# Attention with its weights combined six chunks behind the scores, paired maxima and another factor chain

## The chip, the cores and the metric

The kernel runs on the 8 cores of one Trainium2 chip. Each core holds the whole input sequence up to its own 256 tokens and computes the output of these 256. The metric is the device time of the slowest core in microseconds (us), the median of several runs. In the profile PE is TensorE, PEld its weight loads, DVE is VectorE, ACT is ScalarE, POOL is GpSimd and SP is the engine that issues DMAs.

## What is computed

A decoder block with two branches, a gated DeltaNet and a differential attention, merged by gates, then an output projection and a residual. The change lies in the attention:

```python
def diff_attention(q, k, v, lam):
    ...
        s = jnp.einsum('bqhcd,bkhcd->bhcqk', q_blk, k)
        ...
        p = jax.nn.softmax(jnp.where(causal, s, NEG_INF), axis=-1)
        attn = p[:, :, 0] - lam * p[:, :, 1]
        return jnp.einsum('bhqk,bkhe->bqhe', attn, v)
```

There are 4 heads, each with two components `c` of 64 columns, 2048 keys, and values 128 wide. The output of a head is normalised over its 128 values and multiplied by a gate.

## The kernel before

The program is a row of phases: projections, DeltaNet, attention (`phase_attention`) and output (`phase_output`), one behind the other, with a barrier between them. In the attention phase a **block** is 128 queries of one head; a core has 8 of them (`STEPS`), two per head, and the two blocks of a head are a **group**. A block's 2048 (or 1920) keys are cut in 4 **chunks** of 512 (the last may be 384). So there are 32 chunks (`CU`), numbered through.

The work of a chunk is a pipeline over all engines:

- TensorE, `scores`: for each of the two components a product of queries and keys, a bias, and a low-order product, into a slot of `psS` with two slots (`S_RING`). On the diagonal chunk there is a mask product as well.
- VectorE, `maxima`: the negated row maximum of each component's chunk, `negm`.
- ScalarE, `exps`: exp(score - chunk maximum) into `E`, and the row sum of it into `l`. `E` has a slot for each of 3 blocks (`EBUF`).
- The **factor chain** of a block, once all of its maxima are there: `M` (maximum over chunks), `d` = M - chunk maximum, ScalarE's `f` = exp(d), `fl` = f*l, `L` (sum over chunks), `rL` = 1/L, `rc` = rL times (1, -lambda), `F` = f*rc. `F` is what each chunk's exponentials must be multiplied with.
- GpSimd, `scale`: component 0 of the chunk times its `F`. VectorE, `combine`: plus component 1 times its `F`.
- TensorE `transpose`, ScalarE `evacuate`, TensorE `values`: the combined weights are transposed in `psA`, copied to `aT`, and multiplied with the values into `psO`.
- After a block's last values, VectorE's `block_out` copies it to `oacc`. After a group: `clamp` (VectorE), `squares` (ScalarE), `mean` (VectorE, with `fits`), `rstd` (GpSimd, a power), `normalise` (VectorE: `fits` and `oacc`), `out_transpose` (TensorE), `gate` (VectorE), `out_hi` (ScalarE), `out_lo` (GpSimd).

The order on every engine is that of one list, `turns`. A turn has a main chunk (scores and exponentials) and a tail chunk (scale, combine, transpose). Before the change the tail is the same chunk of the block two blocks earlier (`LAG = 2`), thus 8 chunks behind; turns 0 to 7 have no tail (the **head** of the phase) and turns 32 to 39 no main chunk (the **drain**). Steps of the factor chain are handed out by

```python
            turn["factor_after_max"], due = due[:1], due[1:]
        if turn["tail"] is not None and turn["tail"] < CU:
            turn["factor_after_combine"], due = due[:1], due[1:]
```

so one stands behind a turn's maxima and one behind its combine, and in the drain, without maxima, one behind each combine; those still due at a block's end follow the last combine. The steps of a group are placed by the tail: `GROUP_TURN` says how many turns behind `block_out` each stands. All waits are semaphores: GpSimd's `scale` of a block's first chunk waits for `F`, and all four then run back to back.

## Time and profile before

| | us |
|---|---|
| median of 3 runs | 896.38 |
| all runs | 892.47, 896.38, 930.99 |
| profiled execution, its own time | 894.09 |
| its span, the slowest core (4) | 892.3 |
| spans of the 8 cores | 880.9 to 892.3 |
| granted TensorE clock, means of the cores | 0.924 to 0.940 |

The time is what the device reports for an execution; the span goes from the first to the last instruction of the slowest core, and the difference lies around it. The profile is of core 4, and times in it are counted from the start of its span. The attention phase begins there at about 716 us, its first maximum is at 718.64, and it ends at about 834.5.

### The profile page before, as it was taken

How to read it: one execution, taken by the hardware profiler on the slowest of the kernel's cores; microseconds unless marked ns; L12 is line 12 of the kernel's file. 1: busy time of each engine (PE TensorE's matmuls, PEld its weight loads, DVE VectorE, ACT ScalarE, POOL GpSimd, SP SyncE). 2: the span in 40 equal slices, each digit the busy share in tenths (PEclk: the TensorE clock that was granted, in tenths of full speed). 3: DMA queues.
4: the chain of work that ended last, by engine and by line, in shares of the span. 5: the costliest groups of instructions: out<-in, count | busy, mean ns of one | idle time of the engine just before them, and what ended most of it. 6: DMA issues, size and time to landing. Idle time of an engine off the chain costs nothing. (4 is left out here: it accounts for less than half of the span.)

```text
span 892.3 us, 14203 instructions; the slowest of 8 cores (880.9 to 892.3 us)
## 1 busy us (share of the span) xinstructions
PE 789.6 (88%) x5546; PEld 700.1 (78%) x5546; DVE 517.6 (58%) x1067; ACT 354.5 (40%) x773; POOL 163.2 (18%) x163
## 2 busy tenths in 40 slices
PE   4899999999689999999999989748879779986598
PEld 3899988888568888888888878748779747776596
DVE  3545534334436777554545452996935668996681
ACT  4646432223223343333323345433333456663440
POOL 1000003722201111100000026301000124344320
PEclk9999999999979999999999999956957888998699
DMA  7634433332442336445444359002117969330351
GB/s 193 222 107 123 81 82 96 95 95 74 111 100 59 92 80 145 128 106 138 126 106 127 95 142 234 8 3 48 48 50 147 229 142 275 76 102 7 116 167 48
DMA packets 132706, 98.64 MB, mean 111 GB/s; under 512 B 14240, under 2 KB 120736, under 8 KB 132512
## 3 DMA queue, kind: packets, MB, share of 16 engines
q1 hardware_dynamic: 132640, 97.74, 42.3%
q8 instruction: 44, 0.72, 0.4%
q14 instruction: 22, 0.18, 0.1%
HBM read 70.98 MB, written 26.74 MB: 110 GB/s over the span
## 5 line engine op out<-in xcount | busy, mean ns | idle before, releaser
L58 PE MATMUL ap_ps<-ap_w_hi,h_hi 128*128 128x260 f32 (+1 forms) x400 | 133.0, 333 | 7.1 <-DVE ap_w_lo L425 5.6
L60 PE MATMUL ap_ps<-ap_w_hi,h_lo 128*128 128x260 f32 (+1 forms) x400 | 130.1, 325 | 0.0
L59 PE MATMUL ap_ps<-ap_w_lo,h_hi 128*128 128x260 f32 (+1 forms) x400 | 129.6, 324 | 0.0
L764 DVE SCALAR_TENSOR_TENSOR cp_acc<-cp_ps,taps,cp_acc 128x512 f32<-128x512 f32 (+2 forms) x96 | 72.0, 750 | 71.9 <-ACT cp_acc L700 69.7
L58 PE MATMUL cp_ps<-h_hi,cp_kv_hi 128*128 128x512 f32 x256 | 102.1, 399 | 5.3 <-DVE cp_kv_lo L753 5.3
L59 PE MATMUL cp_ps<-h_lo,cp_kv_hi 128*128 128x512 f32 x256 | 100.9, 394 | 0.0
L60 PE MATMUL cp_ps<-h_hi,cp_kv_lo 128*128 128x512 f32 x256 | 100.8, 394 | 0.0
L58 PEld LDWEIGHTS ap_ps<-ap_w_hi,h_hi 128*128 128x128 f32 x400 | 76.0, 190 | 14.0 <-DVE ap_w_lo L425 6.4
L60 PEld LDWEIGHTS ap_ps<-ap_w_hi,h_lo 128*128 128x128 f32 x400 | 75.9, 190 | 6.4
L59 PEld LDWEIGHTS ap_ps<-ap_w_lo,h_hi 128*128 128x128 f32 x400 | 76.0, 190 | 5.9
L58 PE MATMUL cp_ps_own<-h_hi,cp_own_hi 128*128 128x256 f32 (+1 forms) x224 | 65.5, 292 | 3.4 <-DVE cp_own_lo L753 3.4
L59 PE MATMUL cp_ps_own<-h_lo,cp_own_hi 128*128 128x256 f32 (+1 forms) x224 | 63.2, 282 | 0.0
L60 PE MATMUL cp_ps_own<-h_hi,cp_own_lo 128*128 128x256 f32 (+1 forms) x224 | 63.2, 282 | 0.0
L58 PEld LDWEIGHTS cp_ps<-h_hi,cp_kv_hi 128*128 128x128 f32 x256 | 48.8, 191 | 14.9 <-DVE cp_kv_lo L753 5.6
L700 ACT ACTIVATE cp_acc<-cp_ps,taps 128x512 f32<-128x512 f32 x32 | 22.0, 687 | 91.4 <-PE cp_ps L60 91.4
L60 PEld LDWEIGHTS cp_ps<-h_hi,cp_kv_lo 128*128 128x128 f32 x256 | 48.6, 190 | 10.5
L59 PEld LDWEIGHTS cp_ps<-h_lo,cp_kv_hi 128*128 128x128 f32 x256 | 48.8, 191 | 9.3
L708 ACT ACTIVATE cp_silu<-cp_acc 128x512 f32<-128x512 f32 (+1 forms) x36 | 21.9, 608 | 84.2 <-DVE cp_acc L764 84.2
L1625 ACT ACTIVATE at_E<-at_psS,at_negm 128x512 f32<-128x512 f32 (+1 forms) x64 | 42.5, 672 | 12.9 <-DVE at_negm L1681 12.8
L344 POOL TENSOR_TENSOR ap_rs<-ap_ss,minus_half 128x8 f32<-128x8 f32 x18 | 29.5, 1638 | 96.9 <-DVE ap_ss L481 96.9
L58 PEld LDWEIGHTS cp_ps_own<-h_hi,cp_own_hi 128*128 128x128 f32 x224 | 42.6, 190 | 4.3 <-DVE cp_own_lo L753 4.3
L1681 DVE TENSOR_REDUCE at_negm<-at_psS 128x1 f32<-128x512 f32 (+1 forms) x64 | 40.5, 664 | 8.5 <-PE at_psS L1797 8.2
(263 smaller groups left out, 1798.4 us busy)
## 6 DMA issues: line engine op xcount, KB each, us to landing
w_stage<-in_w_in SPq DMA_DIRECT2D x48, 512.0 KB, 5.4
ap_x_ring<-in_x SPq DMA_DIRECT2D x16, 512.0 KB, 4.6
k_s<-ap_x_ring SPq DMA_DIRECT2D x32, 256.0 KB, 2.8
a_s<-cp_out_t SPq DMA_DIRECT2D x32, 256.0 KB, 3.3
early_keys<-k_s SPq DMA_DIRECT2D x12, 512.0 KB, 22.7
v_s<-ap_v_out SPq DMA_DIRECT2D x16, 256.0 KB, 2.8
dl_K<-a_s SPq DMA_DIRECT2D x16, 256.0 KB, 5.9
dl_V<-a_s SPq DMA_DIRECT2D x16, 256.0 KB, 5.3
```

The lines of the kernel that those rows point to most:

```text
L58: nc.tensor.matmul(out, w_hi, x_hi, start=first, stop=False)
L59: nc.tensor.matmul(out, w_hi, x_lo, start=False, stop=False)
L60: return nc.tensor.matmul(out, w_lo, x_hi, start=False, stop=last)
L344: nc.gpsimd.tensor_tensor(rs[:, m % 2], ss[:, m % 2], k.minus_half[:, 0:2 * HEADS], ALU.pow).then_inc(s_rs, 1)
L700: nc.scalar.activation(acc[:, v % 2, 0:turn.width], bank(turn), ACT.Copy, scale=taps[:, tap_tile(turn), TAPS - 1:TAPS]).then_inc(s_tap3, 1)
L708: nc.scalar.activation(silu[:, v % 2, 0:turn.width], acc[:, v % 2, 0:turn.width], ACT.Silu).then_inc(s_silu, 1)
L764: nc.vector.scalar_tensor_tensor(part, bank(turn, back, start), taps[:, tap_tile(turn), TAPS - 1 - back:TAPS - back], part, ALU.mult, ALU. ...
L1625: nc.scalar.activation(E[:, b % EBUF, comp, c * NB:c * NB + width(b, c)], psS[:, x % S_RING, comp, 0:width(b, c)], ACT.Exp, bias=negm[:, b ...
L1681: nc.vector.tensor_reduce(negm[:, b % EBUF, comp, c:c + 1], psS[:, x % S_RING, comp, 0:width(b, c)], AX_X, ALU.max, negate=True).then_inc( ...
```

## The change

The lag is counted in chunks: the tail is six chunks behind the main chunk, for all turns. `EBUF` stays 3. Turns 0 to 5 have no tail, turns 32 to 37 no main chunk. The two maxima of a chunk are one reduction over both components, which waits for both scores, and the exponentials wait for it. `d` is gone: ScalarE forms `f` from the chunk maximum with `M` as its bias, one instruction per component. `rc` and `F` are replaced by `F0` and `F1`, each multiplying four numbers with scalars of a partition; the scaling waits for `F0`, the first combine of a block for `F1`. In the drain two factor steps stand ahead of a combine and one behind it.

```diff
--- before.py
+++ after.py
@@ -1444,8 +1444,8 @@
 
     GB = OT
     STEPS = HEADS * GB
-    LAG = 2
-    EBUF = LAG + 1
+    LAG = 6
+    EBUF = 3
     head = lambda b: b // GB
     blk = lambda b: TT - OT + b % GB
     chunks = lambda b: blk(b) // 4 + 1
@@ -1460,11 +1460,11 @@
 
 
     turns = []
-    for b in range(STEPS + LAG):
-        n_main, n_tail = (chunks(b) if b < STEPS else 0), (chunks(b - LAG) if b >= LAG else 0)
-        for c in range(max(n_main, n_tail)):
-            turns.append(dict(main=cu(b, c) if c < n_main else None, tail=cu(b - LAG, c) if c < n_tail else None,
-                              step=b, begins=c == 0, ends=c == max(n_main, n_tail) - 1, out=None, group={}))
+    per = chunks(0)
+    assert all(chunks(b) == per for b in range(STEPS))
+    for t in range(CU + LAG):
+        turns.append(dict(main=t if t < CU else None, tail=t - LAG if t >= LAG else None, step=t // per,
+                          begins=t % per == 0, ends=t % per == per - 1, out=None, group={}))
     for y in range(CU, CU + 10):
         turns.append(dict(main=None, tail=y, step=None, begins=False, ends=False, out=None, group={}))
 
@@ -1473,13 +1473,15 @@
     for turn in turns:
         turn["factor_after_max"], turn["factor_after_combine"] = [], []
         if turn["begins"] and 1 <= turn["step"] <= STEPS:
-            due = [(name, turn["step"] - 1) for name in ("fl", "L", "rL", "rc", "F")]
+            due = [(name, turn["step"] - 1) for name in ("fl", "L", "rL", "F0", "F1")]
         if turn["main"] is not None:
             b, c = CHUNKS[turn["main"]]
             if c == chunks(b) - 1:
-                due += [("M", b), ("d", b)]
+                due += [("M", b)]
             turn["factor_after_max"], due = due[:1], due[1:]
-        if turn["tail"] is not None and turn["tail"] < CU:
+        else:
+            turn["factor_after_max"], due = due[:2], due[2:]
+        if turn["step"] is not None:
             turn["factor_after_combine"], due = due[:1], due[1:]
         if turn["ends"]:
             turn["factor_after_combine"] += due
@@ -1494,7 +1496,7 @@
         if b % GB == GB - 1:
             for name, late in GROUP_TURN.items():
                 turns[i + late]["group"][name] = b // GB
-    FC = Steps(("M", "d", "fl", "L", "rL", "rc", "F"))
+    FC = Steps(("M", "fl", "L", "rL", "F0", "F1"))
     KEY_DMAS, QUERY_DMAS = 2, 8
 
 
@@ -1512,8 +1514,8 @@
         Z = sb("Z", [P, 2, GB, P])
         E = sb("E", [P, EBUF, 2, SEQ])
         aT = sb("aT", [P, W_RING, 4, P])
-        negm, l, d, f, fl, F = (sb(n, [P, EBUF, 2, 4]) for n in ("negm", "l", "d", "f", "fl", "F"))
-        M, L, rL, rc = (sb(n, [P, EBUF, 2]) for n in ("M", "L", "rL", "rc"))
+        negm, l, f, fl, F = (sb(n, [P, EBUF, 2, 4]) for n in ("negm", "l", "f", "fl", "F"))
+        M, L, rL = (sb(n, [P, EBUF, 2]) for n in ("M", "L", "rL"))
         oacc, sq, oz = sb("oacc", [P, G_RING, GB, HEAD]), sb("sq", [P, GB, HEAD]), sb("oz", [P, GB, P])
         o_hi, o_lo = (lambda g: k.ahead.o[:, g, 0, :]), (lambda g: k.ahead.o[:, g, 1, :])
         ss, r, fits = sb("ss", [P, GB]), sb("r", [P, GB]), sb("fits", [P, GB])
@@ -1581,7 +1583,7 @@
                 b, c = CHUNKS[y]
                 s, cols = b % EBUF, slice(c * NB, c * NB + width(b, c))
                 if c == 0:
-                    pool.wait_ge(s_fc, FC.after(b, "F"))
+                    pool.wait_ge(s_fc, FC.after(b, "F0"))
                 nc.gpsimd.tensor_tensor(E[:, s, 0, cols], E[:, s, 0, cols], F[:, s, 0, c:c + 1].to_broadcast([P, width(b, c)]),
                                         ALU.mult).then_inc(s_sc, 1)
 
@@ -1612,16 +1614,17 @@
                 nc.scalar.activation(lam_s[:, :], lam_s[:, :], ACT.Exp).then_inc(s_lamx, 1)
 
             def factor_exp(b):
-                act.wait_ge(s_fc, FC.after(b, "d"))
+                act.wait_ge(s_fc, FC.after(b, "M"))
                 n, s = chunks(b), b % EBUF
-                nc.scalar.activation(f[:, s, :, 0:n], d[:, s, :, 0:n], ACT.Exp).then_inc(s_f, 1)
+                for comp in range(2):
+                    nc.scalar.activation(f[:, s, comp, 0:n], negm[:, s, comp, 0:n], ACT.Exp, bias=M[:, s, comp:comp + 1], scale=-1.0).then_inc(s_f, 1)
 
             def exps(x):
                 b, c = CHUNKS[x]
                 if c == 0:
                     act.wait_ge(s_tr, 1 + cu(max(b - EBUF + 1, 0), 0))
+                act.wait_ge(s_mx, x + 1)
                 for comp in range(2):
-                    act.wait_ge(s_mx, 2 * (x) + comp + 1)
                     nc.scalar.activation(E[:, b % EBUF, comp, c * NB:c * NB + width(b, c)], psS[:, x % S_RING, comp, 0:width(b, c)],
                                                 ACT.Exp, bias=negm[:, b % EBUF, comp, c:c + 1], accum_out=l[:, b % EBUF, comp, c:c + 1]).then_inc(s_ex, 1)
 
@@ -1662,36 +1665,31 @@
                 dve.wait_ge(s_lam, 1)
                 nc.vector.tensor_reduce(lam_s[:, :], lam_p[:, :, :], AX_X, ALU.add).then_inc(s_lam, 1)
                 nc.vector.tensor_scalar(danw[:, :], danw[:, :], 1.0 - LAMBDA_INIT, None, ALU.mult).then_inc(s_lam, 1)
-                nc.vector.memset(coef[:, 0:1], 1.0).then_inc(s_lam, 1)
 
             def lambda_weight():
 
                 dve.wait_ge(s_lamx, 1)
                 nc.vector.tensor_tensor(coef[:, 1:2], lam_s[:, 1:2], lam_s[:, 0:1], ALU.subtract).then_inc(s_lam, 1)
+                dve.wait_ge(s_lam, 4)
+                nc.vector.tensor_scalar(coef[:, 1:2], coef[:, 1:2], -LAMBDA_INIT, None, ALU.add).then_inc(s_lam, 1)
                 dve.wait_ge(s_lam, 5)
-                nc.vector.tensor_scalar(coef[:, 1:2], coef[:, 1:2], -LAMBDA_INIT, None, ALU.add).then_inc(s_lam, 1)
-                dve.wait_ge(s_lam, 6)
 
             dve.sem_inc(s_os, O_RING)
             dve.sem_inc(s_oz, 1)
             def maxima(x):
                 b, c = CHUNKS[x]
-                for comp in range(2):
-                    dve.wait_ge(s_S, 2 * (x) + comp + 1)
-                    nc.vector.tensor_reduce(negm[:, b % EBUF, comp, c:c + 1], psS[:, x % S_RING, comp, 0:width(b, c)], AX_X,
-                                            ALU.max, negate=True).then_inc(s_mx, 1)
+                dve.wait_ge(s_S, 2 * (x + 1))
+                nc.vector.tensor_reduce(negm[:, b % EBUF, :, c], psS[:, x % S_RING, :, 0:width(b, c)], AX_X,
+                                        ALU.max, negate=True).then_inc(s_mx, 1)
 
             def factor_step(name, b):
                 s, n, p = b % EBUF, chunks(b), b
                 wide = lambda ap: ap[:, s, :, None].to_broadcast([P, 2, n])
                 if name == "M":
-                    dve.wait_ge(s_mx, 2 * (cu(b + 1, 0)))
+                    dve.wait_ge(s_mx, cu(b + 1, 0))
                     nc.vector.tensor_reduce(M[:, s, :], negm[:, s, :, 0:n], AX_X, ALU.min).then_inc(s_fc, 1)
-                if name == "d":
-                    dve.wait_ge(s_fc, FC.after(p, "M"))
-                    nc.vector.tensor_tensor(d[:, s, :, 0:n], wide(M), negm[:, s, :, 0:n], ALU.subtract).then_inc(s_fc, 1)
                 if name == "fl":
-                    dve.wait_ge(s_f, p + 1)
+                    dve.wait_ge(s_f, 2 * (p + 1))
                     dve.wait_ge(s_ex, 2 * (S_RING + cu(b + 1, 0)))
                     nc.vector.tensor_tensor(fl[:, s, :, 0:n], f[:, s, :, 0:n], l[:, s, :, 0:n], ALU.mult).then_inc(s_fc, 1)
                 if name == "L":
@@ -1700,17 +1698,18 @@
                 if name == "rL":
                     dve.wait_ge(s_fc, FC.after(p, "L"))
                     nc.vector.reciprocal(rL[:, s, :], L[:, s, :]).then_inc(s_fc, 1)
-                if name == "rc":
+                if name == "F0":
                     dve.wait_ge(s_fc, FC.after(p, "rL"))
-                    nc.vector.tensor_tensor(rc[:, s, :], rL[:, s, :], coef[:, :], ALU.mult).then_inc(s_fc, 1)
-                if name == "F":
-                    dve.wait_ge(s_fc, FC.after(p, "rc"))
-                    nc.vector.tensor_tensor(F[:, s, :, 0:n], f[:, s, :, 0:n], wide(rc), ALU.mult).then_inc(s_fc, 1)
+                    nc.vector.tensor_scalar(F[:, s, 0, 0:n], f[:, s, 0, 0:n], rL[:, s, 0:1], None, ALU.mult).then_inc(s_fc, 1)
+                if name == "F1":
+                    nc.vector.tensor_scalar(F[:, s, 1, 0:n], f[:, s, 1, 0:n], rL[:, s, 1:2], coef[:, 1:2], ALU.mult, ALU.mult).then_inc(s_fc, 1)
 
             def combine(y):
                 b, c = CHUNKS[y]
                 s, cols = b % EBUF, slice(c * NB, c * NB + width(b, c))
                 dve.wait_ge(s_sc, y + 1)
+                if c == 0:
+                    dve.wait_ge(s_fc, FC.after(b, "F1"))
                 nc.vector.scalar_tensor_tensor(E[:, s, 0, cols], E[:, s, 1, cols], F[:, s, 1, c:c + 1], E[:, s, 0, cols],
                                                ALU.mult, ALU.add).then_inc(s_cb, 1)
```

How it moves the instructions of VectorE: first, the head of the phase, around the first combine (the `SCALAR_TENSOR_TENSOR` on `at_E`). Before:

```order
L1705 TENSOR_TENSOR at_rc<-at_rL,at_coef 128x2
L1708 TENSOR_TENSOR at_F<-at_f,at_rc 128x8
L1689 TENSOR_REDUCE at_M<-at_negm 128x2
L1692 TENSOR_TENSOR at_d<-at_M,at_negm 128x8
L1681 TENSOR_REDUCE at_negm<-at_psS 128x1 x2
L1696 TENSOR_TENSOR at_fl<-at_f,at_l 128x8
L1714 SCALAR_TENSOR_TENSOR at_E<-at_E,at_F 128x512
```

Now:

```order
L1682 TENSOR_REDUCE at_negm<-at_psS 128x2
L1700 RECIPROCAL at_rL<-at_L 128x2
L1703 TENSOR_SCALAR at_F<-at_f,at_rL 128x4
L1682 TENSOR_REDUCE at_negm<-at_psS 128x2
L1705 TENSOR_SCALAR at_F<-at_f,at_rL,at_coef 128x4
L1713 SCALAR_TENSOR_TENSOR at_E<-at_E,at_F 128x512
L1682 TENSOR_REDUCE at_negm<-at_psS 128x2
L1690 TENSOR_REDUCE at_M<-at_negm 128x2
```

The first combine has come forward by two maxima, and `M` and `d` of the next block no longer stand between `F` and it.

Second, the end of a group, from the maxima behind `mean` on. Before:

```order
L1681 TENSOR_REDUCE at_negm<-at_psS 128x1 x2
L1702 RECIPROCAL at_rL<-at_L 128x2
L1714 SCALAR_TENSOR_TENSOR at_E<-at_E,at_F 128x512
L1705 TENSOR_TENSOR at_rc<-at_rL,at_coef 128x2
L1722 COPY at_oacc<-at_psO 128x128
L1681 TENSOR_REDUCE at_negm<-at_psS 128x1 x2
L1708 TENSOR_TENSOR at_F<-at_f,at_rc 128x8
L1714 SCALAR_TENSOR_TENSOR at_E<-at_E,at_F 128x512
L1742 TENSOR_TENSOR at_fits<-at_fits,at_r 128x2
L1744 TENSOR_TENSOR at_oacc<-at_oacc,at_fits 128x256
L1681 TENSOR_REDUCE at_negm<-at_psS 128x1 x2
L1689 TENSOR_REDUCE at_M<-at_negm 128x2
```

Now:

```order
L1736 TENSOR_SCALAR at_ss<-at_ss 128x2
L1682 TENSOR_REDUCE at_negm<-at_psS 128x2
L1690 TENSOR_REDUCE at_M<-at_negm 128x2
L1713 SCALAR_TENSOR_TENSOR at_E<-at_E,at_F 128x512
L1721 COPY at_oacc<-at_psO 128x128
L1682 TENSOR_REDUCE at_negm<-at_psS 128x2
L1694 TENSOR_TENSOR at_fl<-at_f,at_l 128x8
L1713 SCALAR_TENSOR_TENSOR at_E<-at_E,at_F 128x512
L1697 TENSOR_REDUCE at_L<-at_fl 128x2
L1741 TENSOR_TENSOR at_fits<-at_fits,at_r 128x2
L1743 TENSOR_TENSOR at_oacc<-at_oacc,at_fits 128x256
L1682 TENSOR_REDUCE at_negm<-at_psS 128x2
```

`fits` and `oacc` (the normalisation) stood one turn behind `F`; now they stand in the turn between `L` and `rL`, ahead of `F0`.

Third, the drain, up to the first combine of the last block (the row behind `F` and `F1`, or behind the one on 384 columns). Before:

```order
L1696 TENSOR_TENSOR at_fl<-at_f,at_l 128x8
L1751 SCALAR_TENSOR_TENSOR at_oz<-at_psT,at_danw,at_Z 128x256
L1714 SCALAR_TENSOR_TENSOR at_E<-at_E,at_F 128x512
L1699 TENSOR_REDUCE at_L<-at_fl 128x2
L1722 COPY at_oacc<-at_psO 128x128
L1714 SCALAR_TENSOR_TENSOR at_E<-at_E,at_F 128x512
L1702 RECIPROCAL at_rL<-at_L 128x2
L1726 TENSOR_SCALAR at_sq<-at_oacc 128x256
L1714 SCALAR_TENSOR_TENSOR at_E<-at_E,at_F 128x384
L1705 TENSOR_TENSOR at_rc<-at_rL,at_coef 128x2
L1708 TENSOR_TENSOR at_F<-at_f,at_rc 128x8
L1714 SCALAR_TENSOR_TENSOR at_E<-at_E,at_F 128x512
```

Now:

```order
L1690 TENSOR_REDUCE at_M<-at_negm 128x2
L1713 SCALAR_TENSOR_TENSOR at_E<-at_E,at_F 128x512
L1721 COPY at_oacc<-at_psO 128x128
L1694 TENSOR_TENSOR at_fl<-at_f,at_l 128x8
L1697 TENSOR_REDUCE at_L<-at_fl 128x2
L1713 SCALAR_TENSOR_TENSOR at_E<-at_E,at_F 128x512
L1700 RECIPROCAL at_rL<-at_L 128x2
L1725 TENSOR_SCALAR at_sq<-at_oacc 128x256
L1703 TENSOR_SCALAR at_F<-at_f,at_rL 128x4
L1705 TENSOR_SCALAR at_F<-at_f,at_rL,at_coef 128x4
L1713 SCALAR_TENSOR_TENSOR at_E<-at_E,at_F 128x384
L1713 SCALAR_TENSOR_TENSOR at_E<-at_E,at_F 128x512
```

Between `fl` and the last factor there were three combines, and now there is one.

## Rows read from the trace of the kernel before

**Rows 1.** The page: each engine's busy time, share of the span, instructions
```profile
PE 789.6 (88%) x5546; PEld 700.1 (78%) x5546; DVE 517.6 (58%) x1067; ACT 354.5 (40%) x773; POOL 163.2 (18%) x163
```

**Rows 2.** Stretches of the attention phase: busy time by engine, granted clock, DMA
```profile
718.64:733.70 15.06, 14.82 (x59) 8.21 (x58) 12.80 (x32) 11.54 (x34) 0.99 (x1) 0.87 0.82 168
733.70:804.88 71.18, 64.21 (x409) 50.85 (x407) 63.14 (x131) 46.14 (x124) 31.04 (x29) 0.95 0.56 150
804.88:834.50 29.62, 18.05 (x119) 16.68 (x119) 15.31 (x39) 8.78 (x19) 9.85 (x11) 0.84 0.02 5
```

**Rows 3.** The same view, two stretches of full turns
```profile
748.70:770.40 21.70, 21.70 (x149) 17.78 (x149) 18.45 (x42) 16.34 (x45) 6.19 (x5) 1.00 0.77 180
770.40:804.88 34.48, 30.22 (x202) 23.98 (x200) 31.56 (x65) 21.32 (x57) 17.23 (x16) 1.00 0.23 66
```

**Rows 4.** Timeline, VectorE, turns 4 to 8: start, us, operation
```profile
726.86 1.28 DVE L1681 TENSOR_REDUCE at_negm<-at_psS 128x1 f32<-128x512 f32 x2
729.47 1.39 DVE L1681 TENSOR_REDUCE at_negm<-at_psS 128x1 f32<-128x512 f32 x2
732.73 1.04 DVE L1692 TENSOR_TENSOR at_d<-at_M,at_negm 128x8 f32<-128x8 f32 x1
734.90 0.88 DVE L1696 TENSOR_TENSOR at_fl<-at_f,at_l 128x8 f32<-128x8 f32 x1
735.70 1.39 DVE L1714 SCALAR_TENSOR_TENSOR at_E<-at_E,at_F 128x512 f32<-128x512 f32 x1
```

**Rows 5.** TensorE's waits, 737 to 802 (sum, times, longest), and one wait by timeline
```profile
PE at_psA L1804 <- DVE at_E L1714: 6.5, 5, 2.7
728.47 0.50 PE L1793 MATMUL at_psS<-early_keys,early_q 128*128 128x512 f32 x1 [0.24 <-ACT at_E L1625]
```

**Rows 6.** Operations by tile: shortest/median/longest ns, first and last start
```profile
L1692 DVE TENSOR_TENSOR at_d<-at_M,at_negm x8: 158/164/1044, 726.8 to 806.9; 128x8 f32<-128x8 f32 x8
L1714 DVE SCALAR_TENSOR_TENSOR at_E<-at_E,at_F x32: 607/744/1509, 735.7 to 823.4; 128x512 f32<-128x512 f32 x28, 128x384 f32<-128x384 f32 x4
L1625 ACT ACTIVATE at_E<-at_psS,at_negm x64: 571/686/704, 719.4 to 806.3; 128x512 f32<-128x512 f32 x56, 128x384 f32<-128x384 f32 x8
L1705 DVE TENSOR_TENSOR at_rc<-at_rL,at_coef x8: 146/150/993, 732.3 to 815.1; 128x2 f32<-128x2 f32 x8
L1742 DVE TENSOR_TENSOR at_fits<-at_fits,at_r x4: 147/576/993, 777.4 to 831.3; 128x2 f32<-128x2 f32 x4
L1744 DVE TENSOR_TENSOR at_oacc<-at_oacc,at_fits x4: 424/827/1228, 778.5 to 831.5; 128x256 f32<-128x256 f32 x4
L1726 DVE TENSOR_SCALAR at_sq<-at_oacc x4: 266/710/1128, 765.5 to 828.9; 128x256 f32<-128x256 f32 x4
```

**Rows 7.** Timeline, VectorE: the combine of chunk 13
```profile
772.95 1.51 DVE L1714 SCALAR_TENSOR_TENSOR at_E<-at_E,at_F 128x512 f32<-128x512 f32 x1 [0.56 <-POOL at_E L1585]
```

**Rows 8.** Timeline, VectorE, drain: last maxima, combines 28 and 31
```profile
804.88 1.27 DVE L1681 TENSOR_REDUCE at_negm<-at_psS 128x1 f32<-128x512 f32 x2
816.59 0.75 DVE L1714 SCALAR_TENSOR_TENSOR at_E<-at_E,at_F 128x512 f32<-128x512 f32 x1 [1.16 <-POOL at_E L1585]
823.37 0.74 DVE L1714 SCALAR_TENSOR_TENSOR at_E<-at_E,at_F 128x512 f32<-128x512 f32 x1
```

**Rows 9.** Timeline, ScalarE, drain
```profile
807.12 0.21 ACT L1617 ACTIVATE at_f<-at_d 128x8 f32<-128x8 f32 x1
810.83 0.41 ACT L1640 ACTIVATE ahead_o<-at_oz 128x256 fp32r<-128x256 f32 x1
```

**Rows 10.** Timeline, GpSimd, drain
```profile
811.31 0.73 POOL L1594 TENSOR_TENSOR ahead_o<-at_oz,ahead_o 128x256 fp32r<-128x256 f32 x1 [6.64 <-ACT ahead_o L1640]
815.51 1.04 POOL L1585 TENSOR_TENSOR at_E<-at_E,at_F 128x512 f32<-128x512 f32 x1 [1.69 <-DVE at_F L1708]
818.22 0.70 POOL L1590 TENSOR_TENSOR at_r<-at_ss,minus_half 128x2 f32<-128x2 f32 x1 [1.67 <-DVE at_ss L1737]
818.89 3.48 POOL L1585 TENSOR_TENSOR at_E<-at_E,at_F 128x512 f32<-128x512 f32 x3
```

## The prediction

> **What bounds the kernel now.** I read the page first: of 892.3 us of span on the slowest core TensorE is busy for 88%, VectorE for 58% [rows 1]. The run that was profiled took 894.09 us, so 1.8 us lie around the span; the undisturbed timed runs, 892.47 and 896.38, lie on both sides of it, so I make the sum against 894.1 and read the result as a median.
>
> The change touches only the attention phase. Its stretches [rows 2] are set by landmarks: the first maximum (718.64), the maxima of turn 8, in which the first combine stands (733.70), those of the last turn, 31 (804.88), the end of the phase (834.5). A turn is one chunk of scores. Head: 8 turns in 15.1 us, scores alone. Main: 23 turns in 71.2 us, TensorE busy 64.2 and VectorE 63.1 of it. Drain: 29.6 us, in which TensorE works 18.1 and VectorE 15.3, so a chain of waits sets it and no engine. The output phase, 57.8 us to the span's end, is not touched. The main stretch falls in two [rows 3]. From 748.7 to 770.4 TensorE is busy without a gap, 21.7 us for 8 turns, which is 2.71 per turn. From 770.4 on it is busy 30.2 of 34.5 us and VectorE 31.6: VectorE sets the pace there.
>
> Why VectorE is slow there shows where its operations are listed with their shortest, median and longest time [rows 6]. A combine of 512 columns takes 0.74 us, and up to 1.51. `d`, 128x8, takes 0.16 or up to 1.04; `rc` 0.15 or 0.99; `fits` 0.15 or 0.99; the normalising product 0.42 or 1.23; the clamp 0.27 or 1.13. The long ones stand where GpSimd is at a scaling (1.04 [rows 10]): while the four of block 0 run, `d` takes 1.04, `fl` 0.88 and the combine 1.39 [rows 4]. The maxima, which read PSUM, take 0.64 apiece with a scaling beside them or without.
>
> **Part 1, the drain.** Let T be the start of the last maxima (804.88). Now the chain is: exponentials, `f` from T+2.2 to T+2.5 [rows 9], then `fl`, `L`, `rL`, `rc` with the combines of chunks 25 to 27 between, and `F`, so that `F` of the last block stands at T+10.4 and GpSimd begins its scaling at T+10.6 [rows 8, 10]. The combine of chunk 28 starts at T+11.7, GpSimd's `rstd` of group 2 at T+13.3, and its last three scalings, 3.48 us, at T+14.0; the last combine starts at T+18.5, ends at T+19.2 [rows 8, 10], and 10.4 us of normalising, gating and splitting follow, which stay as they are.
>
> After: six chunks (26 to 31) are left at turn 32 instead of eight. Both maxima are one reduction of 1.2 us, so the exponentials start at T+1.3 and are through at T+2.7; ScalarE then has `out_hi` of group 1 (0.41) and the two `f` exponentials (0.2 each) [rows 9], to T+3.6. `fl` and `L` stand ahead of combine 26: T+3.9. Combine 26 must await GpSimd, whose `out_lo` of group 1 waits for `out_hi`: T+3.3, 0.73 long as at 811.31 [rows 10], then the scaling of 26 (1.04) to T+5.1. Combine 26 with GpSimd beside it takes 1.3 (T+6.4), `rL` and the clamp 0.3 (T+6.7), `F0` 0.15; GpSimd scales chunk 28 from T+6.9 to T+8.0 while combine 27 runs. Combine 28 starts at T+8.0, where it was T+11.7. All behind it goes as now. **Gain 3.7 us.** Bounds: if the `out_lo` of group 1 were out of the way, combine 26 would start at T+3.9 and the gain be 4.9; if the small steps are held by GpSimd's scalings as `d` is (0.84 each, `F0` and `F1`), it is 2.0.
>
> **Part 2, the main stretch.** Tails now begin in turn 6. (a) Turns 6 and 7 have carried scores alone; the step from turn 6 (729.47) to turn 8 (733.70) took 4.2 us [rows 2, 4]. With transposes and values they take 2.71 each as the full turns of [rows 3]: **+1.2**. That work was in the drain, and its removal there is counted. (b) The longest of five waits of the transposes for a combine, 2.7 us [rows 5], is the first of all, since `M`, `d` (1.04), `fl` (0.88) and a combine of 1.39 stand in turn 8 [rows 4]. Now `F0` of block 0 stands at the end of turn 5, a scaling (1.04) is through while the maxima of turn 6 run (1.2), and the combine (up to 1.39) follows: the wait is some 1.4. **-1.3**. (c) In the stretch from 770.4 TensorE has the other four waits, 3.8 us of the 6.5 [rows 5], and busy time and span differ by 4.3 [rows 3]. VectorE has there two long `rc` (0.84 more than a short one), two long `fits` (0.84), two long products (0.81), one long clamp (0.86) [rows 6]: 5.8 us in all. After, `d`, `rc` and the two-source `F` are gone, and the scalings of a block start a turn and a half later against its neighbours (`F0` at the end of its second turn, combines in the third and fourth), so that clamp and normalisation, now in a block's first turns, meet an idle GpSimd. What stays is the `rstd` that holds chunk 13's scaling (0.56 of wait and 0.77 on the combine) [rows 7], and one more contended combine per block (0.4 to 0.8). Two groups free about 6 us of VectorE and give 1.5 to 3 back. TensorE can return 4.3 at most; I take **-2.5**, between 0 and -4.3. (d) One reduction of 1024 columns for two of 512 saves the 0.07 us between two of them, 2 us of VectorE over 32 turns; I count it inside (c). (e) Two waits are new: the combine of a block's first chunk awaits `F1`, the instruction ahead of it on VectorE, so behind it queue only what a late scaling would hold anyway; and the first exponential of a chunk awaits both maxima, which part 3 prices. The queue of loads gains: a head's values are free two turns earlier for the load of the next but one, and the exponentials' wait for transposes of three blocks before gets two turns more room, so both stay at nothing. ScalarE has one more 0.2 us exponential per block; it is busy 46 of 71 us [rows 2], so it is hidden, and uncovered it would be 1.6.
>
> At `F1` a row and a page meet. The one single-source TENSOR_SCALAR that is seen beside GpSimd is the clamp on 128x256, 1.13 us for 0.27 [rows 6]; small ones are seen only without it, and I count `F1` at 0.15. The Trainium skill, page "SBUF — State Buffer", section "Who interferes with whom", says that tensor_scalar can enter a mode that takes the port pair shared with GpSimd, while a reduction never does: by this rule `F1` is held like `d`, and the trace agrees for the clamp, with its 1.13. The sum by it would be that of the third rival, 892.2; with `F1` at 0.15 it is 889.2.
>
> **Part 3, the head.** Each slot of the two-slot score ring now goes scores of both components (an estimate of 1.4: TensorE is busy 14.8 of 15.1 us in the head [rows 2], and a turn takes it 1.3 at the full clock [rows 4]), one reduction (1.2), first exponential (0.69 [rows 6]), three hand-overs (0.1 each, an estimate from the gap between `F`'s end and the scaling behind it): 3.6 us per two turns, 1.8 per turn, where turn 6 now comes 2.6 us after turn 4, 1.3 per turn [rows 4]. The first turns are bound by scores at a lower clock (0.87 granted in the mean of the head [rows 2]). Three steps at half a microsecond: **+1.4**; between 0 and 2.8 (six steps). In the main stretch 3.6 per two turns lies below 5.4, so the pairing is covered there by TensorE's work.
>
> **The sum.** Head +1.4, turns 6 and 7 +1.2, first combine -1.3, contention -2.5, drain -3.7: -4.9 us. 894.1 - 4.9 = **889.2 us**. The bounds added up: +2.8+1.2+0-0-2.0 = +2.0, and 0+1.2-2.7-4.3-4.9 = -10.7.
>
> **Rivals.**
> First: little comes of it, since the main stretch gives nothing in (c) (VectorE's work shrinks but it then waits for TensorE, for scores and for a block's values) and the drain brings 3: +1.4+1.2-1.3-3 = -1.7, 892.4. For it: before 770.4 TensorE had no gap to give back [rows 3]. Against it: VectorE is 92% busy from there on, and four waits of TensorE are for it.
> Second: the contention goes altogether (-4.3) and the drain gives 4.9: -7.9, 886.2. For it: most of the long operations stand at places that move off the scalings. Against it: a block's first two combines now stand among its own scalings.
> Third: `F1` is held until a scaling ends, and the combine behind it until another one does: 0.84 more in each of seven blocks, 5.9, of which some 3 show since TensorE binds half of the blocks: -1.9, 892.2. The clamp's 1.13 speaks for it [rows 6]; against it, in the second block of a group GpSimd is idle at `F1`, as its `rstd` waits. It is the rule of the page named above.
> Fourth, slower: **the paired maximum delays the first exponential in every turn.** Its price is one reduction without the overlap, 0.6 us per turn, 31 times 0.6 = 19 if each turn pays; less 4.9, that is +14, 908. It decides against the change as soon as more than 8 turns pay. For it: TensorE already waited for an exponential at 728.47, though 0.24 us [rows 5]. Against it: no other such wait is in the phase, and the ring has 1.8 us per two turns to spare.
> That the change isn't what it says is ruled out by the order: six chunks of lag in every engine's row.
>
> **How the numbers follow.** Forecast (887.5 to 891.5) 0.46; first rival 0.20; third 0.12; second 0.15; fourth 0.07. The two small cases and the spread of the timed runs (4 us) widen the range: 883 to 897 leaves out most of the fourth and a little of each end. A change under 2% (18 us) can't be told from none by a measurement of this kernel's kind, and the best case is 1.2%. Within 2%: 0.94; slower by more only if nearly all turns pay and the gains fail, 0.03; faster 0.03, for what the rows don't show.
>
> **What would show it.** The profile after should have: from the first maximum to the last about 1 to 3 us shorter than 86.2; from the last maxima to the phase's end 26 instead of 29.6, with `F0` of the last block some 6.7 us behind T; the first transposes' wait halved; `fits`, `oacc` and the clamp at 0.15, 0.43 and 0.28; the first six turns 1.4 us longer. `F1` at 0.15 or at 0.9 decides on the third rival. ScalarE's waits for the maxima beyond the head, and TensorE's for exponentials, would show the fourth. I am wrong if the main stretch doesn't shorten, or if the output phase, 57.8 us, changes its length.

## The result, and the profile after

The changed kernel took 884.35 us in the median of 8 runs (882.18 to 902.88), the kernel before, on the same chip, 894.42 (890.15 to 964.86). Three of the eight runs before and one after were slow, over 1.5% above the fastest of their kernel, and the ratio leaves them out. It is 0.9915, with an interval of 0.9894 to 0.9937: some 7.6 us less, and a change that is real though it is within 2%. The measured time lies inside the forecast range of 883 to 897, but below the band of 887.5 to 891.5 that was called most likely. The forecast was 889.2: it gave 4.9 of the 7.6 us, and it started from 894.1, where the other five runs before have a median of 891.9. The profiled run took 884.2 us; its slowest core is core 2, with a span of 882.5.

The forecast's rows are those of core 4, the slowest of before. To compare like with like I took the landmarks on every core of both traces: S, the start of the first scores; the start of the maxima of turns 4 and 8; T, the start of the last maxima; and the end of the phase, here the end of VectorE's last `gate` ([rows 2] go on to the end of the last `out_lo`, 1.25 us later).

| stretch, us | before, core 2 | after, core 2 | before, core 4 | after, core 4 | before, median of 8 | after, median |
|---|---|---|---|---|---|---|
| S to turn 8 | 16.4 | 20.0 | 16.7 | 20.0 | 16.7 | 20.0 |
| turn 8 to T | 68.5 | 63.5 | 71.2 | 63.6 | 69.6 | 63.5 |
| T to phase end | 27.3 | 23.6 | 28.3 | 23.6 | 27.3 | 23.6 |
| whole phase | 112.1 | 107.1 | 116.3 | 107.1 | 113.7 | 107.1 |
| phase end to span end | 59.1 | 58.9 | 59.1 | 58.8 | 59.1 | 58.7 |

Behind the phase next to nothing moved, and ahead of it S stands at 709 to 717 us before and at 712 to 716 after (median 714.9 and 714.3), so the change shows in the attention phase. On core 2 the phase gave 5.0 us, on core 4 it gave 9.1: before, the cores lay between 112.1 and 116.3 us, after, between 106.6 and 107.2. That spread is the part that the forecast had not seen, and I come to it below.

Core 2 of the kernel before, in four stretches: S to the maxima of turn 6, to those of turn 8, to T, to the phase's end; the bounds lie 0.05 us behind the landmarks (us; busy time of each engine with its number of instructions; TensorE's granted clock; share of the DMA engines; GB/s).

```profile
715.00:727.11 12.11, 11.88 (x43) 6.49 (x44) 8.78 (x23) 7.83 (x23) 0.29 (x1) 0.80 0.68 146
727.11:731.35 4.24, 4.24 (x21) 2.48 (x20) 4.10 (x10) 3.66 (x12) 1.04 (x2) 1.00 0.96 187
731.35:799.88 68.53, 61.51 (x408) 48.83 (x407) 62.73 (x131) 46.25 (x124) 31.01 (x29) 1.00 0.60 156
799.88:827.10 27.22, 16.35 (x119) 14.90 (x119) 15.26 (x39) 8.37 (x18) 9.12 (x10) 0.91 0.02 5
```

The same stretches of the kernel after, same core. They answer to [rows 2].

```profile
716.46:731.46 15.00, 13.61 (x45) 7.20 (x45) 8.63 (x17) 8.56 (x26) 0.96 (x2) 0.79 0.70 162
731.46:736.47 5.01, 3.60 (x19) 1.98 (x19) 4.74 (x6) 3.19 (x10) 3.57 (x4) 1.00 1.05 221
736.47:800.01 63.54, 61.57 (x416) 49.94 (x417) 55.64 (x102) 47.70 (x132) 25.73 (x25) 1.00 0.55 152
800.01:823.58 23.57, 15.32 (x112) 13.78 (x111) 14.63 (x34) 7.86 (x20) 9.12 (x10) 0.89 0.02 6
```

From turn 8 to T TensorE is busy for the same 61.5 us, and its idle time fell from 7.0 to 2.0; VectorE's busy time fell by 7.1 and no longer sets the pace there. TensorE's busy time from S to T rose from 77.7 to 78.8, and in the drain it fell by 1.0.

T stands on VectorE, and this hides something. Before, TensorE's last scores end 2.9 us ahead of T, as VectorE is behind; now they end 0.1 us ahead of it. These are the same two phases of core 2, cut at the end of TensorE's last scores instead, before and after:

```profile
714.95:796.89 81.94, 75.24 (x451) 55.79 (x452) 72.65 (x156) 56.16 (x154) 29.87 (x29) 0.97 0.65 161
796.89:827.08 30.19, 18.79 (x139) 16.96 (x138) 18.21 (x43) 9.95 (x23) 11.60 (x12) 0.92 0.02 5
```
```profile
716.46:799.89 83.43, 78.65 (x477) 58.99 (x478) 68.90 (x124) 59.33 (x165) 30.26 (x30) 0.96 0.61 158
799.89:823.58 23.69, 15.44 (x113) 13.90 (x112) 14.75 (x34) 7.98 (x20) 9.12 (x10) 0.89 0.02 6
```

Seen from TensorE, the stretch with scores grew by 1.5 us (3.4 more of work, with 8 more transposes and 16 more products with values, the tails of two chunks, and 1.9 less of waiting), and the part behind the last scores shrank by 6.5.

What TensorE waited for from S to T, first before and then after, by its timeline on core 2 (start, us, what it did behind the wait, and in brackets the idle time and what ended it).

```profile
726.05 0.50 PE L1793 MATMUL at_psS<-early_keys,early_q 128*128 128x512 f32 x1 [0.23 <-ACT at_E L1625]
...
734.74 0.66 PE L1804 MATMUL at_psA<-ident,at_E 128*128 128x128 f32 x4 [2.73 <-DVE at_E L1714]
...
776.74 0.66 PE L1804 MATMUL at_psA<-ident,at_E 128*128 128x128 f32 x4 [1.30 <-DVE at_E L1714]
...
802.01 1.11 PE L1804 MATMUL at_psA<-ident,at_E 128*128 128x128 f32 x4 [2.68 <-DVE at_E L1714]
```

```profile
729.77 0.49 PE L1792 MATMUL at_psS<-early_keys,early_q 128*128 128x512 f32 x1 [0.69 <-ACT at_E L1628]
...
734.40 0.66 PE L1803 MATMUL at_psA<-ident,at_E 128*128 128x128 f32 x4 [1.42 <-DVE at_E L1713]
...
792.10 0.66 PE L1803 MATMUL at_psA<-ident,at_E 128*128 128x128 f32 x4 [0.75 <-DVE at_E L1713]
...
806.68 0.66 PE L1803 MATMUL at_psA<-ident,at_E 128*128 128x128 f32 x4 [2.96 <-DVE at_E L1713]
```

The rows answer to [rows 5]. The first wait for a combine went from 2.73 to 1.42 us. Four others (0.87, 1.30, 0.69 and 0.89: 3.75 us) became three (0.73, 0.49 and 0.75: 1.97). In the head there are now three waits for an exponential (0.46, 0.24 and 0.69: 1.39 us) where there was one of 0.23. The 2.68 before and the 2.96 after belong to the drain, but for the 0.5 us by which the former begins ahead of T.

Small operations of VectorE by tile in the kernel after (shortest, median and longest ns). They answer to [rows 6].

```profile
L1713 DVE SCALAR_TENSOR_TENSOR at_E<-at_E,at_F x32: 594/746/1510, 733.0 to 815.3; 128x512 f32<-128x512 f32 x28, 128x384 f32<-128x384 f32 x4
L1703 DVE TENSOR_SCALAR at_F<-at_f,at_rL x8: 218/225/229, 730.4 to 806.8; 128x4 f32<-128x4 f32 x8
L1705 DVE TENSOR_SCALAR at_F<-at_f,at_rL,at_coef x8: 278/281/811, 732.6 to 806.9; 128x4 f32<-128x4 f32 x8
```
```profile
L1725 DVE TENSOR_SCALAR at_sq<-at_oacc x4: 267/282/293, 760.1 to 819.2; 128x256 f32<-128x256 f32 x4
L1743 DVE TENSOR_TENSOR at_oacc<-at_oacc,at_fits x4: 424/426/426, 771.1 to 821.9; 128x256 f32<-128x256 f32 x4
```
```profile
L1741 DVE TENSOR_TENSOR at_fits<-at_fits,at_r x4: 144/146/161, 770.9 to 821.7; 128x2 f32<-128x2 f32 x4
```

The clamp, the normalising product and `fits` are all short now: 0.28, 0.43 and 0.15 us, as forecast. `F0` never takes more than 0.23 us. `F1` is held by a scaling in three of eight blocks on this core (0.75, 0.81 and 0.81 us, against 0.28).

The drain, VectorE and then GpSimd, from T = 800.01. It answers to [rows 8, 10].

```profile
800.01 1.22 DVE L1682 TENSOR_REDUCE at_negm<-at_psS 128x2 f32<-128x1024 f32 x1
...
803.90 0.42 DVE L1694 TENSOR_TENSOR at_fl<-at_f,at_l 128x8 f32<-128x8 f32 x1 [1.46 <-ACT at_f L1620]
...
805.33 1.30 DVE L1713 SCALAR_TENSOR_TENSOR at_E<-at_E,at_F 128x512 f32<-128x512 f32 x1 [0.81 <-POOL at_E L1587]
...
806.81 0.22 DVE L1703 TENSOR_SCALAR at_F<-at_f,at_rL 128x4 f32<-128x4 f32 x1
...
807.13 2.09 DVE L1713 SCALAR_TENSOR_TENSOR at_E<-at_E,at_F 128x384 f32<-128x384 f32 x2
...
815.25 0.74 DVE L1713 SCALAR_TENSOR_TENSOR at_E<-at_E,at_F 128x512 f32<-128x512 f32 x1
```
```profile
803.57 0.72 POOL L1596 TENSOR_TENSOR ahead_o<-at_oz,ahead_o 128x256 fp32r<-128x256 f32 x1 [4.75 <-ACT ahead_o L1643]
...
807.11 1.04 POOL L1587 TENSOR_TENSOR at_E<-at_E,at_F 128x512 f32<-128x512 f32 x1 [1.03 <-DVE at_F L1703]
810.11 0.70 POOL L1592 TENSOR_TENSOR at_r<-at_ss,minus_half 128x2 f32<-128x2 f32 x1 [1.96 <-DVE at_ss L1736]
810.77 3.48 POOL L1587 TENSOR_TENSOR at_E<-at_E,at_F 128x512 f32<-128x512 f32 x3
```

`fl` at T+3.9, combine 26 at T+5.3, `F0` at T+6.8, the scaling of chunk 28 at T+7.1, `rstd` at T+10.1, the last combine at T+15.2, where it was T+18.5 on core 4 and T+18.9 on core 2. The forecast had T+3.9, T+5.1, T+6.7 and T+6.9 for the first four. The row at 807.13 holds combines 27 and 28: 27, on 384 columns, takes 1.43 us beside the scaling of 28, where it took 0.61 before, and 28 starts at T+8.5 instead of the forecast T+8.0.

### The profile page after: what moved, and what is told of

It reads as the page before. It is cut to its first block and busy times, and to the rows that moved or that the text cites. A ratio compares the mean times of both kernels' runs of the same rounds, so it can differ in the third digit from the quotient of the medians.

```text
span 882.5 us, 14178 instructions; the slowest of 8 cores (877.6 to 882.5 us)
## 1 busy us (share of the span) xinstructions
PE 786.4 (89%) x5546; PEld 697.6 (79%) x5546; DVE 510.4 (58%) x1026; ACT 355.3 (40%) x781; POOL 160.9 (18%) x163
## 5 line engine op out<-in xcount | busy, mean ns | idle before, releaser
L449 DVE SCALAR_TENSOR_TENSOR h_lo<-ap_psT,norm_w_sb,h_hi 128x128 fp32r<-128x128 f32 x128 | 34.6, 344 | 18.2 <-ACT h_hi L380 18.2
## 6 DMA issues: line engine op xcount, KB each, us to landing
early_keys<-k_s SPq DMA_DIRECT2D x12, 512.0 KB, 22.4
```

Of the source, the lines that this page charges most:

```text
L449: last = nc.vector.scalar_tensor_tensor(h_lo[:, c, t * P:(t + 1) * P], psT[:, b, i * P:(i + 1) * P], k.norm_w[:, c:c + 1], h, ALU.mult, AL ...
```

## The experiments

All kernels are variants of the changed one. Ratios are against the kernel before, on the same chip; phases are from one profiled execution of each kernel. Most of the ratios' intervals overlap with that of the kernel after, so it is the stretches of the traces that tell the variants apart.

**The maxima unpaired.** The edit gives each component its own reduction again; lag and chain stay. The exponentials wait for their own component's maximum again (not shown).

```diff
...
-                dve.wait_ge(s_S, 2 * (x + 1))
-                nc.vector.tensor_reduce(negm[:, b % EBUF, :, c], psS[:, x % S_RING, :, 0:width(b, c)], AX_X, ...
+                for comp in range(2):
+                    dve.wait_ge(s_S, 2 * x + comp + 1)
+                    nc.vector.tensor_reduce(negm[:, b % EBUF, comp, c:c + 1], ...
```

> The changed kernel with two maxima per chunk again (one reduction per component, each exponential waiting for its own); lag of six, new factor chain kept. Theory: the pairing costs only in the head, where the score ring is bound by latency (15.0 us from the first scores to turn 6 on core 2, against 12.1 before), and gives nothing later, since TensorE is busy 61.6 of 63.5 us in the main stretch. Then the head goes back to about 12.3, main stays at 63.5 from turn 8 on, and the time is 2 to 3 us below the changed kernel's 884.3: 881.8, ratio to before about 0.988. Rival: the pairing's 0.07 us per turn on VectorE is what took the waits out of the main stretch: then main grows by 2 and the time stays near 884.

Measured: 882.18 us (4 runs), ratio 0.9894 (0.9854 to 0.9934). The phase is 105.6 us on core 2 for 107.1, with 18.4 from S to turn 8 (20.0 with pairs), 63.9 to T (63.5) and 23.3 behind T (23.6). From S to 765 us TensorE has one wait left, for the first combine:

```profile
730.59 0.66 PE L1804 MATMUL at_psA<-ident,at_E 128*128 128x128 f32 x4 [2.02 <-DVE at_E L1714]
```

The landmarks on the maxima move with this edit, since a single maximum can start once its own component's scores are there. Counted to the end of TensorE's last scores, it is 82.0 us with single maxima and 83.4 with pairs, and 23.6 and 23.7 behind it: pairing costs 1.5 us of phase and returns nothing, so it is no part of the gain. That is the theory, and the rival is out; the time, 882.18, came out as expected, but its interval overlaps that of the kernel after. The trace also has `F1` held in most blocks, with the stretch from turn 8 to T only 0.3 us longer:

```profile
L1706 DVE TENSOR_SCALAR at_F<-at_f,at_rL,at_coef x8: 269/816/1044, 728.0 to 803.2; 128x4 f32<-128x4 f32 x8
```

**The factor chain of before at lag six** (`M`, `d`, `fl`, `L`, `rL`, `rc`, `F`; pairs stay).

```diff
-            due = [(name, turn["step"] - 1) for name in ("fl", "L", "rL", "F0", "F1")]
+            due = [(name, turn["step"] - 1) for name in ("fl", "L", "rL", "rc", "F")]
...
-                due += [("M", b)]
+                due += [("M", b), ("d", b)]
```

> The changed kernel with the factor chain of before (d, rc and F on both components with two SBUF sources, F behind the maxima of a block's third turn), lag of six and paired maxima kept. Theory: the lag of six rests on the short chain. The first scaling of a block then starts behind the maxima of the turn in which its combine stands, so VectorE waits 1.1 us per block there, and d falls beside the scalings again (0.84): 2 us per block on VectorE, of which TensorE's idle time hides little: main 7 to 12 us longer, drain 1.5 longer, time 893 to 898, ratio 1.00. Rival: the shorter lag alone makes the gain, the chain is worth a microsecond: 885 to 886.

Measured: 894.6 us (10 runs), ratio 1.002 (0.9999 to 1.0041), as expected. The gain is gone. Turn 8 to T takes 70.2 us on core 2. Behind T it takes 23.0 to 23.2 us on five cores, like the kernel after, and not the 1.5 more that was expected; on the other three it takes 24.4 to 25.7. The waits of core 2 (sum, times, longest) say why:

```profile
DVE at_E L1715 <- POOL at_E L1587: 8.5, 8, 1.2
PE at_psA L1805 <- DVE at_E L1715: 7.5, 7, 2.3
```

With `rc` ahead of one `F`, the factor comes a turn later, GpSimd scales late, VectorE waits for it 8.5 us and TensorE for VectorE 7.5 (3.4 in the kernel after). The lag of six rests on the short chain.

**Lag eight with the new chain and pairs.**

```diff
-    LAG = 6
+    LAG = 8
```

> The changed kernel with a lag of eight chunks, new chain and paired maxima kept. Theory: most of the gain in the main stretch is of the chain and of where its steps stand, not of the lag: turns 6 and 7 carry scores alone again (3.7 instead of 5.0 us), main from turn 8 on 64 to 66, the drain two chunks longer, but no longer behind the last factor, 25 to 26 instead of 23.6: in all 885 to 887, ratio 0.992 to 0.994. Rival, that of the prediction's drain term: the lag is worth the whole 3.7 us of the drain and more, 888 to 890.

Measured: 889.92 us (10 runs), ratio 0.9983 (0.9962 to 1.0003). My theory of a small share for the lag fell here. The phase on core 2 is 112.0 us, no less than before. Against the kernel after, 3.4 us lie behind T (27.0 for 23.6), 3.1 between turn 8 and T (66.6 for 63.5), and 1.7 are saved from S to turn 8. The small steps stand beside other scalings at this lag, and are held again:

```profile
L1703 DVE TENSOR_SCALAR at_F<-at_f,at_rL x8: 221/224/1001, 729.7 to 805.4; 128x4 f32<-128x4 f32 x8
L1705 DVE TENSOR_SCALAR at_F<-at_f,at_rL,at_coef x8: 281/490/924, 731.6 to 805.5; 128x4 f32<-128x4 f32 x8
```
```profile
L1725 DVE TENSOR_SCALAR at_sq<-at_oacc x4: 285/710/1125, 763.9 to 823.6; 128x256 f32<-128x256 f32 x4
```

`F0` is up to 1.00 us and the clamp 0.71 in the median, for 0.23 and 0.28 in the kernel after. T misleads here too: counted to the end of the last scores this kernel takes 83.0 us (83.4 in the kernel after), with TensorE waiting 6.2 us (4.8), and 29.0 behind it (23.7). So contention shows as at most 1.4 us of waiting up to there, and most of the loss stands behind the scores, where two chunks more are left. With pairs in both, lag alone gives no shorter phase (116.7 us on core 2, 112.1 before), and neither does the chain alone (112.0); both together give 5 us. Since the pairs cost 1.5 us in the kernel after, the new chain alone without them may be worth as much; no run here has that.

**A longer first wait.** Ahead of GpSimd's very first scaling stand six small writes to a tile that nothing reads, so that the first combine comes later. Nothing else differs.

```diff
...
+                if y == 0:
+                    for n in range(6):
+                        nc.gpsimd.memset(pad[:, :], 0.0).then_inc(s_pad, 1)
+                        pool.wait_ge(s_pad, n + 1)
```

> The changed kernel with six small memsets on GpSimd ahead of the very first scaling (some 1.5 us), so that TensorE's wait for the first combine grows from 1.4 to about 2.9 us, as long as before the change (2.7). Everything else as changed. Theory of the clock: in the trace before, cores 0, 3, 4, 6 and 7 fell to the lower granted clock for a while in the 10 us behind that wait, and no core does after the change; the shorter wait is why. Then several cores show a stretch at the lower clock again behind the first combine, and the phase grows by 1.5 plus 1 on those cores: 886 to 888. Rival: the dips have another cause; then no core shows one, and the time grows by 1.5 or less, 884.5 to 885.8.

Measured: 886.98 us (10 runs), ratio 0.9933 (0.9905 to 0.996), by the theory of the clock. TensorE's first wait for a combine is 2.64 us for 1.42:

```profile
730.64 0.66 PE L1808 MATMUL at_psA<-ident,at_E 128*128 128x128 f32 x4 [2.64 <-DVE at_E L1718]
```

and behind it the granted clock falls, on core 2 as here and on all other cores between 0.57 and 0.86 of full speed in one or two such stretches (the third number from the end of a row is the clock):

```profile
731.00:735.00 4.00, 4.00 (x15) 2.67 (x14) 2.90 (x4) 2.57 (x8) 1.26 (x2) 0.57 1.02 377
735.00:739.00 4.00, 4.00 (x26) 3.12 (x26) 2.99 (x9) 3.17 (x9) 0.81 (x1) 1.00 1.02 407
```

From turn 4 to turn 8 it takes 11.2 to 12.0 us, where the kernel after takes 8.9 to 9.2, and the rest is as there: the phase is 109.8 us in the median of the cores for 107.1. So 1.2 us more of waiting cost 2.7 of phase. In the ratios it is 1.6 us, and their intervals overlap, so the price is known from one profiled execution of each kernel.

**`F1` ahead of `F0`, both behind the combine of the block's second turn.**

```diff
...
-            due = [(name, turn["step"] - 1) for name in ("fl", "L", "rL", "F0", "F1")]
+            due = [(name, turn["step"] - 1) for name in ("fl", "L", "rL", "F1", "F0")]
...
-            turn["factor_after_combine"], due = due[:1], due[1:]
+            n = 2 if due[:1] and due[0][0] == "F1" else 1
+            turn["factor_after_combine"], due = due[:n], due[n:]
...
```

> The changed kernel with F1 and F0 both behind the combine of a block's second turn, F1 ahead, so that neither stands beside a scaling. Theory: F1 is a one-source operation that GpSimd's scaling holds back (0.75 to 0.81 us in three of eight blocks, where it takes 0.28 alone), but since TensorE is busy 97% of the main stretch, the 0.5 us per held F1 is hidden: F1 at 0.28 in all blocks, main stretch from turn 8 on 63.2 to 63.7 as now, time 884 to 885. Rival, the third one of the prediction: the hold is paid in the blocks where it falls, 1.5 us in all: main 62, time 882.8.

Measured: 882.3 us (4 runs), ratio 0.989 (0.9859 to 0.9922). `F1` is now never held:

```profile
L1706 DVE TENSOR_SCALAR at_F<-at_f,at_rL,at_coef x8: 274/282/291, 728.7 to 803.9; 128x4 f32<-128x4 f32 x8
```

Turn 8 to T takes 63.1 us for 63.5, the way from turn 4 to 8 is 0.7 shorter, and the drain 0.3 longer: 0.9 us less of phase on core 2. The three long `F1` of the kernel after had been 1.5 us too long together and had cost 0.4 in the main stretch, so most of the hold was hidden. The 0.7 is another matter: `F1` of block 0 takes 0.28 in both, but it no longer stands between the maxima and the first combine, which now runs 1.07 us for 1.36, and TensorE's first wait is 0.62 us for 1.42. The result lies between the two expectations, and the times alone can't tell this kernel from the one after.

**`out_lo` of each group two tails later**, so that in the drain it doesn't stand ahead of the scaling of chunk 26.

```diff
-    for y in range(CU, CU + 10):
+    for y in range(CU, CU + 12):
...
-    GROUP_TURN = dict(clamp=0, squares=1, mean=2, normalise=4, transpose=5, gate=6, split=7)
+    GROUP_TURN = dict(clamp=0, squares=1, mean=2, normalise=4, transpose=5, split_lo=9, gate=6, split=7)
```

> The changed kernel with GpSimd's out_lo of a group two tails later, behind the scalings of the block that it now interrupts. Theory (the lower bound of the prediction's drain): in the drain combine 26 no longer waits for out_hi and out_lo, so the last factor and all behind it come 1.0 to 1.2 us earlier: 22.4 to 22.6 us from the last maxima to the last gate where it is 23.6; main unchanged, time 883.2. Rival: another chain is close behind (the values and the block's copy, the rstd of the third group), and the drain shortens by less than 0.4.

Measured: 884.85 us (4 runs), ratio 0.9905 (0.9873 to 0.9936). The last combine ends 14.3 us behind T on every core (16.0 before the edit), but the phase ends at T+21.8 on three cores alone, and at T+23.0 to T+24.4 on five; the 22.4 to 22.6 of the expectation is found on none. Core 2 is one of the three, core 3 one of the five:

```profile
805.00:808.00 3.00, 2.19 (x19) 2.10 (x20) 2.96 (x6) 0.65 (x2) 1.66 (x2) 1.00 0.02 5
808.00:811.00 3.00, 3.00 (x30) 3.00 (x28) 0.88 (x2) 1.56 (x3) 0.49 (x1) 1.00 0.00 0
811.00:814.00 3.00, 0.25 (x3) 0.06 (x1) 1.41 (x6) 0.42 (x1) 0.89 (x2) 1.00 0.00 0
```

Core 3: a wait of the transposes for a combine, by TensorE's timeline, and the stretches behind it:

```profile
809.40 1.11 PE L1803 MATMUL at_psA<-ident,at_E 128*128 128x128 f32 x4 [2.80 <-DVE at_E L1713]
```
```profile
808.00:811.00 3.00, 1.59 (x8) 1.60 (x9) 2.97 (x5) 0.44 (x1) 2.25 (x2) 0.61 0.02 5
811.00:814.00 3.00, 3.00 (x16) 3.00 (x16) 0.99 (x2) 0.75 (x2) 0.00 (x0) 0.50 0.00 0
814.00:817.00 3.00, 3.00 (x22) 3.00 (x22) 0.48 (x1) 1.01 (x2) 0.09 (x1) 0.75 0.00 0
```

Core 2 had the same wait of 2.80 us and kept its full clock; core 3 went to 0.61, 0.50 and 0.75 behind it. On five of eight cores most of the gain in the chain of waits was lost to the clock.

**Unpaired and late `out_lo`** (both edits above together).

> Two maxima per chunk and the late out_lo together. Theory: the two places are far apart in time, so the gains add: phase 105.6 - 1.1 = 104.5 us, time about 881. Rival: with two maxima the last exponentials start earlier, so out_lo no longer holds anything, and the late out_lo gives nothing on top: 105.5.

Measured: 882.98 us (4 runs), ratio 0.9886 (0.9854 to 0.9918), with a phase of 103.7 to 104.8 us. The phase came out as the theory has it; the time is 2 us above it, and can't be told from those of the two edits alone.

**All three: unpaired, late `out_lo`, `F1` first.**

> Two maxima per chunk, late out_lo, and F1 ahead of F0 behind the second turn's combine. Theory: as the kernel with the first two; with two maxima F1 is held in more blocks (0.82 in the median), but TensorE waits 2.1 us in all of the main stretch, so there is at most a microsecond: 880 to 881. Rival: F1 held is what keeps the remaining waits: 879.

Measured: 882.82 us (4 runs, 879.95 to 884.94), ratio 0.9877 (0.9838 to 0.9916). The time lies above both expectations. The phase is 102.2 to 102.7 us on five cores, 4.5 below the kernel after, but 105.2, 105.4 and 108.7 on the other three. There the drain takes 23.6 to 24.7 for 22.3, with a granted clock of 0.57 in 8 us of it on the longest, and the first four turns take 11.1 to 12.9 for 9.7. It is the shortest phase of all kernels on most cores; its time can't be told from those of the others, since the slowest core sets it.

## Why the prediction was right, and where it was not

On core 2, whose clock stayed full through the main stretch in both kernels, the terms can be set beside TensorE's own account, busy time and waits from the rows above:

| term | forecast | core 2 |
|---|---|---|
| turns 6 and 7 carry tails | +1.2 | +1.1: TensorE busy from S to T, 77.7 to 78.8 |
| pairs in the head | +1.4 | +1.2: waits for exponentials, 0.23 to 1.39; 1.5 less of phase when unpaired |
| first combine | -1.3 | -1.3: 2.73 to 1.42 |
| contention | -2.5 | -2.3: four waits of 3.75 to three of 1.97, and 0.5 of idle ahead of T |
| drain | -3.7 | -3.7: T to phase end, 27.3 to 23.6 |
| sum | -4.9 | -5.0: 112.1 to 107.1 |

The three waits are the mechanisms that the forecast named, at nearly its prices. The close fit of the rest is in part luck, in three places.

- The first term. It is about the tails of two chunks. Up to T TensorE does only 4 more transposes and 3 more products with values than before, which is the transposes of one chunk and some of its products. Up to the end of its last scores it does two chunks' more, and its busy time is 3.4 us longer. Cut at T, the phase has -1.3 ahead and -3.7 behind, as in the forecast; cut at the end of the last scores, it has +1.5 and -6.5. The sum doesn't depend on the cut, but the split does.
- The drain. The first four links that the forecast timed held within 0.2 us. The fifth, combine 28 at T+8.0, came at T+8.5, because combine 27 was itself held by the scaling (1.43 us); the forecast had it through by then. Against T+11.7 on core 4, from whose rows the 3.7 was worked out, the gain is 3.2; it is 3.7 on core 2, where combine 28 had stood at T+12.2. The bound of 4.9, with `out_lo` out of the way, is of the right kind: moving it brought the last combine 1.7 us forward, more than the 1.2 of the bound.
- The sum. In the first 13 us behind S the granted clock of core 2 is 0.81 before and 0.76 after, so after the change it lost 0.6 us more to the lower clock at the start. Core 1 has 0.80 and 0.81 there and full clock in the main stretch of both kernels, and its phase gave 5.6 us (112.3 to 106.7). Core 5, full too in both main stretches, gave 6.0. So the gain without the clock is nearer 5.6 than 4.9.

**The largest miss is a term that was not in the sum: TensorE's clock.** The forecast took its stretches from core 4, in whose row the granted clock of the main stretch is 0.95 and that of the drain 0.84 [rows 2], and it priced the first wait of 2.7 us [rows 5] at its length. Core 4 of the kernel before, TensorE behind that wait, and the stretches that follow:

```profile
737.14 1.12 PE L1804 MATMUL at_psA<-ident,at_E 128*128 128x128 f32 x4 [2.71 <-DVE at_E L1714]
```
```profile
735.00:739.00 4.00, 1.86 (x7) 1.47 (x8) 4.00 (x8) 1.63 (x6) 1.53 (x2) 0.67 1.03 208
739.00:743.00 4.00, 4.00 (x15) 2.69 (x14) 2.41 (x7) 2.47 (x8) 1.26 (x1) 0.50 1.01 359
743.00:747.00 4.00, 4.00 (x30) 3.49 (x30) 3.72 (x6) 2.52 (x9) 3.54 (x4) 0.98 0.97 334
```

The clock is at its lower level, 1.2 GHz, from 739 to 743, and TensorE's busy time in the main stretch is 64.2 us, where core 2 did the same work in 61.5. The kernel after has, on core 4:

```profile
732.13:795.68 63.55, 61.58 (x416) 49.95 (x417) 55.66 (x102) 47.70 (x132) 25.76 (x25) 1.00 0.53 148
```

61.6 us, at full clock. These 2.6 us on core 4, 1.1 on cores 0, 3 and 7 and 1.4 on core 6 (69.6 and 70.0 for 68.5 from turn 8 to T), and 1.1 and 2.5 in the drains of cores 4 and 6 (granted clock 0.86 and 0.83, for 0.91 on core 2), lie beyond the sum; since the slowest core sets the time, they count where that core has them. That a first wait of this length goes with the fall, and one of 1.4 doesn't, was tested by putting the length back: all eight cores fell. A wait doesn't do it each time, though: cores 1, 2 and 5 of the kernel before had the same one, 2.72 us on core 1, and kept their clock. What decides between them stays open; no run here varied it. The timed runs agree with this account: over 22 of them before and 7 after, the slowest core's span has a median of 891.3 and 882.5 us, 8.8 less, and the fastest core's 882.5 and 876.9, 5.6 less, as on core 1. That the fall makes up the rest of the 7.6 us is reckoned from the stretches by core, not shown by a run that changed the clock alone.

**The landmarks that the forecast named.** It counts from the first maxima. From them to those of turn 6 the way is 1.1 us longer on core 4 (10.8 to 12.0) and 1.6 on core 2 (10.4 to 12.0), for the +1.4 of the forecast. What it had not counted lies ahead of them: the first maximum now waits for both scores and starts 3.0 us behind S instead of 1.7, so that from S to turn 6 it is 2.9 us longer on core 2 (12.1 to 15.0). Of these TensorE worked 1.7 (busy 11.9 before, 13.6 after) and waited 1.2. Turns 6 to 8 came at +0.8. From the first maxima to the last it is 80.6 us on core 2 (719.44 to 800.01) and on core 4, where it was 83.2 and 86.2: 2.6 shorter on the one, within the 1 to 3 that was forecast, and 5.7 on the other, where the clock is in it. From T to the end of the last `out_lo` it is 24.8 us for the 26 that was forecast, and 29.6 before on core 4: 3.2 of this are the chain, and 1.5 lie behind the last combine, where core 4 had its lower clock before. The output phase kept its length, 57.9 and 57.6.

**The rivals.** The third, `F1` held by GpSimd, has its mechanism and not its price: the hold is there (0.81 us in three of eight blocks), but from turn 8 to T TensorE was busy 97% of the time, and with the hold taken away this stretch gave 0.4 us, not 3. The rule of the Trainium skill, page "SBUF — State Buffer", section "Who interferes with whom", that tensor_scalar can take the port pair shared with GpSimd, is borne out for 4 columns as for 256: the trace has 0.81 for 0.28 at `F1`, and 1.04 with the maxima unpaired. `F1` takes 0.28 us unheld, where the forecast counted 0.15. Two factors of 0.22 and 0.28 us stand where one of 0.16 stood; no run prices that alone. The fourth, an exponential delayed in every turn, is not there beyond the head: none of TensorE's waits in the main stretch is for ScalarE. The first and the second both missed: contention gave 2.3 us, neither nothing nor 4.3, and the drain 3.7, neither 3 nor 4.9. The second's time, 886.2, lies nearer to the measured one than the forecast, but not for its reasons.

**A reason that I had put too low.** I treated lag and chain as terms that add up. They don't: with pairs in all three, lag six with the old chain has a ratio of 1.002, lag eight with the new one 0.998, both together 0.9915. The shorter drain comes with the lag, as the old chain has it too. The main stretch's gain depends on where a block's small steps stand against GpSimd's scalings, and that depends on both.

## What to carry to other kernels

Cost each term on the engine that sets the end, by its busy time and its waits, and check it there; a landmark on another engine moves by other amounts, and a table whose terms share such a landmark with the forecast agrees more easily than it should. Before summing, compare the stretches and the clock of all cores: a core that is longer for its clock alone shows what a fall behind a wait of TensorE costs beyond the wait, and a gain in a chain of waits can be lost to it again. When a pipeline's lag is shortened, ask first whether the steps that must fit in it have become fewer.

## What the runs showed of the hardware that I had not expected

- Behind the first wait for a combine TensorE's granted clock fell, in the rows of 4 us that follow, on five of eight cores where the wait was 2.7 us (before), on all eight at 2.6 (lengthened) and at 2.1 to 2.5 (old chain), on one of eight at 2.0 (unpaired), on none at 1.4 (after) and at 0.2 to 0.5 (lag eight). The length alone doesn't decide: with `out_lo` late, core 0 waited 2.15 us there and kept its full clock. In the drain of the kernel after it fell on every core, on core 2 behind a wait of 2.96 us and to 0.50, while unpaired, with a wait of 2.80 us in the same place, it is 0.98 on core 2 over the whole drain.
- A TENSOR_SCALAR over 4 columns with two factors takes 0.28 us, and 0.75 to 1.04 in the blocks where a scaling of GpSimd holds it; the RECIPROCAL over 2 columns took 0.15 to 0.16, beside a scaling too (before, two of eight blocks on each core).
- One reduction of 2 x 512 columns takes 1.22 us where two took 1.27: pairing saves 0.05 us on the engine, and costs the overlap with the scores (1.5 us of phase, unpaired against the kernel after).
